# Hybrid block on eight cores: another order at the end of the plain tiles, slabs split earlier, nine raw slots in place of three

**Profile.** The page is one execution under the profiler, slowest core; times in us unless marked ns, Lnnn a source line. Parts: engine busy times, 40 slices in busy tenths (PEclk is TensorE's granted clock), DMA queues, the critical chain, the costliest instruction groups (busy, mean ns, idle before and its releaser), DMA issues.

```text
span 909.7 us, 12351 instructions; the slowest of 8 cores (902.5 to 909.7 us)
## 1 busy us (share of the span) xinstructions
PE 850.6 (94%) x4924; PEld 791.6 (87%) x4924; DVE 667.6 (73%) x959; ACT 396.8 (44%) x490; POOL 55.7 (6%) x43
## 2 busy tenths in 40 slices
PE   3999399999999999999999799999999998889896
PEld 3999399999999999999999789988987787866665
DVE  4889555887668666775777746868999977967776
ACT  5434213334214313341342334463225687676665
POOL 3300000000000000000002411100000022000000
PEclk9999799999999999999999899999999999999999
DMA  8220312213112321131123035565322557888994
GB/s 247 77 94 1 93 47 93 93 47 130 55 48 93 101 75 49 55 139 48 47 93 139 19 121 183 178 225 186 134 98 93 176 188 253 289 273 307 312 311 158
DMA packets 20937, 122.06 MB, mean 134 GB/s; under 512 B 2448, under 2 KB 2704, under 8 KB 9104
## 3 DMA queue, kind: packets, MB, share of 16 engines
q1 hardware_dynamic: 19872, 118.80, 38.0%
q10 hardware_dynamic: 864, 1.95, 0.7%
q0 software_dynamic: 144, 0.52, 0.2%
HBM read 120.74 MB, written 0.52 MB: 133 GB/s over the span
## 4 chain that ended last, share of the span: by engine, by line
PE 69%; DVE 13%; DMA 10%; ACT 4%; issue 3%; POOL 1%; SPq 0%; DVEq 0%; ACTq 0%
PE ps L593 9%; PE ps L597 9%; PE ps L596 9%; DMA raw<-w_slabs 8%; PE ps L515 8%; PE ps L516 8%; PE ps L517 8%; PE ps L545 6%; PE ps L547 6%; PE ps L549 6%; DVE w_lo L1352 4%; ACT w_hi L1047 2%; DMA x_t<-x_in 2%; DVE raw L1384 1%; DVE w_lo L1343 1%
## 5 line engine op out<-in xcount | busy, mean ns | idle before, releaser
L1352 DVE TENSOR_TENSOR w_lo<-raw,w_hi 128x1024 fp32r<-128x1024 f32 x154 | 187.1, 1240 | 58.1 <-ACT w_hi L1047 57.6
L1047 ACT ACTIVATE w_hi<-raw 128x1024 fp32r<-128x1024 f32 x154 | 158.1, 1055 | 129.4 <-PE ps L515 82.9
L1033 ACT ACTIVATE w_hi<-raw 128x1024 fp32r<-128x1024 f32 (+1 forms) x109 | 100.7, 928 | 179.7 <-PE ps L545 77.1
L1343 DVE TENSOR_TENSOR w_lo<-raw,w_hi 128x1024 fp32r<-128x1024 f32 (+1 forms) x109 | 116.9, 1077 | 53.2 <-ACT w_hi L1033 52.7
L545 PE MATMUL ps<-f_hi,w_hi 128*128 128x352 f32 x352 | 115.2, 328 | 16.9 <-DVE x_t L1540 14.7
L547 PE MATMUL ps<-f_lo,w_hi 128*128 128x352 f32 x352 | 114.9, 327 | 0.0
L593 PE MATMUL ps<-h_hi,w_hi 128*128 128x352 f32 x288 | 92.9, 323 | 0.0
L596 PE MATMUL ps<-h_lo,w_hi 128*128 128x352 f32 x288 | 92.9, 322 | 0.0
L597 PE MATMUL ps<-h_hi,w_lo 128*128 128x352 f32 x288 | 92.9, 322 | 0.0
L549 PE MATMUL ps<-f_hi,w_lo 128*128 128x352 f32 x352 | 86.4, 327 | 0.0
L545 PEld LDWEIGHTS ps<-f_hi,w_hi 128*128 128x128 f32 x352 | 67.5, 192 | 17.5 <-DVE x_t L1540 15.0
(11 more groups left out here) (199 smaller groups left out, 1654.0 us busy)
## 6 DMA issues: line engine op xcount, KB each, us to landing
raw<-w_slabs SPq DMA_DIRECT2D x92, 1024.0 KB, 6.0
raw<-w_slabs SPq DMA_DIRECT2D x18, 768.0 KB, 4.8
raw<-w_slabs SPq DMA_DIRECT2D x18, 256.0 KB, 3.3
x_t<-x_in ACTq DMA_DIRECT2D x5, 352.0 KB, 13.5
x_t<-x_in SPq DMA_DIRECT2D x3, 352.0 KB, 13.1
raw<-w_slabs SPq DMA_DIRECT2D x2, 512.0 KB, 8.0
dist<-dists SPq DMA_DIRECT2D x1, 640.0 KB, 7.2
gain_row<-final_gain POOLq DMA_DIRECT2D x1, 512.0 KB, 4.5
```

Of the source, the lines that this page charges most:

```text
L1047: a.activation(ring_slab(w_hi, s), raw_slab(s), ACT.Copy).then_inc(slab_rounded, 1)
L1343: v.tensor_tensor(ringed(w_lo, first, n, wide), staged(d, at, n, wide), ringed(w_hi, first, n, wide).bitcast(F32), ALU.subtract).then_inc( ...
L1352: v.tensor_tensor(ring_slab(w_lo, s), raw_slab(s), ring_slab(w_hi, s).bitcast(F32), ALU.subtract).then_inc(slab_split, 1)
```

**Old kernel.**

| what | us |
|---|---|
| measured, median of 2 runs | 918.73 (913.75 to 923.71) |
| the profiled execution | 911.45 |
| its span on the slowest core (all cores 902.5 to 909.7) | 909.7 |
| PE busy | 850.6 (94%) |
| DVE busy | 667.6 (73%) |
| ACT busy | 396.8 (44%) |
| POOL busy | 55.7 (6%) |

**Task.**

```python
x = x + 0.5 * swiglu_ffn(rmsnorm(x, ffn1_norm), w_gate1, w_up1, w_down1)   # D_FF = 2816
h = rmsnorm(x, mix_norm)
u_conv, q, k, v, g_conv, g_attn = split(h @ w_in)                           # D_MODEL = 1024
y_conv = layernorm_silu(depthwise_conv31(glu(u_conv))) @ conv_w_out
attn   = three groups of 4 heads, (window, dilation) = (128,1), (512,4), (2048,16),
         ALiBi bias, merged by their softmax denominators
x = x + (sigmoid(g_conv) * y_conv + sigmoid(g_attn) * (attn @ attn_w_out)) @ w_o
x = x + 0.5 * swiglu_ffn(rmsnorm(x, ffn2_norm), w_gate2, w_up2, w_down2)
return rmsnorm(x, final_norm)                                               # x: 1 x 1024 x 1024, float32
```

**Modification.** Forms: the form B11 is made from `squares2` in place of a spare of `raw`, ahead of the rest of B21 and T4, and the last two forms are finished between the first updates of `x_t` of chunk 0. The load of tile 4 waits for form T4 only, that of tile 5 for B22. In chunk 0 the weight sums for tile 4 move from j = 0 to j = 3 and those for tile 5 from j = 4 to j = 5, the splitting of tile 4's granules begins at j = 3, and PE starts three down products ahead of the last hidden tile in place of two. Slabs: the first mixer slabs are rounded and split between the down updates of the last chunk. Slots: loads from number 31 on have two more raw slots, from 43 one more, and from 48 three more; they lie where forms, values and gates are dead by then. The bytes loaded and the products are the same.

```diff
--- before.py
+++ after.py
@@ -144,6 +144,22 @@
 N_RAW = 3
 N_W = RING // 2
+EXTRA_FROM = ((S_V[0][3] + N_W) // 2 + N_RAW, (S_CONV + N_W) // 2 + N_RAW + 2, (S_WO + N_W) // 2 + N_RAW + 3)
+EXTRA_SLOTS = ((3, 4), (5,), (6, 7, 8))
+SLOT, LAST_IN_SLOT, LOAD_NUMBER = [], [], []
+_free = list(range(N_RAW))
+for _d in range(N_DMAS):
+    for _at, _slots in zip(EXTRA_FROM, EXTRA_SLOTS):
+        if _d == _at:
+            _free = list(_slots) + _free
+    _slot = _free.pop(0)
+    _free.append(_slot)
+    _before = [_e for _e in range(_d) if SLOT[_e] == _slot]
+    SLOT.append(_slot)
+    LAST_IN_SLOT.append(_before[-1] if _before else None)
+    LOAD_NUMBER.append(len(_before) + 1)
+N_SLOTS = N_RAW + sum(len(_slots) for _slots in EXTRA_SLOTS)
 X_BEFORE = (0, 4, 6, 7)
 V_NORM1, V_MIX, V_NORM2, V_LNG, V_LNB, V_DWB = range(0, 48, 8)
@@ -218,16 +234,21 @@
             n_hi = alloc("n_hi", [P, KT, P], F32R, attention)
             n_lo = alloc("n_lo", [P, KT, P], F32R, attention)
-            alloc("attention_rest", [P, 2 * KT * TOKENS - KEYS - 2 * D_MODEL - 2 * SLOTS * P - 2 * KT * P], F32, attention)
+            late_raw = alloc("late_raw", [P, 2, 2 * SLAB], F32, attention)
+            alloc("attention_rest", [P, 2 * KT * TOKENS - KEYS - 2 * D_MODEL - 2 * SLOTS * P - 2 * KT * P - 4 * SLAB], F32,
+                  attention)
             v_tok = [alloc(f"v_tok{g}", [P, BLOCKS[g], SLOTS * P], F32, attention) for g in range(GROUPS)]
             x_own = alloc("x_own", [P, D_MODEL], F32, attention)
             dist = alloc("dist", [P, KEYS], F32, attention)
             y = alloc("y", [P, KT, P], F32, attention)
         with ExitStack() as second:
-            alloc("attention_place", [P, KEYS + 2 * D_MODEL + 2 * SLOTS * P + 2 * KT * P], F32, second)
+            last_raw = alloc("last_raw", [P, 3, 2 * SLAB], F32, second)
+            alloc("attention_place", [P, 2 * KT * TOKENS - 6 * SLAB], F32, second)
             f2_hi = alloc("f2_hi", [P, FT, P], F32R, second)
             f2_lo = alloc("f2_lo", [P, FT, P], F32R, second)
+            alloc("x_own_place", [P, sum(BLOCKS) * SLOTS * P + D_MODEL - 2 * FT * P], F32, second)
+            later_raw = alloc("later_raw", [P, 2 * SLAB], F32, second)
         alloc("h_place", [P, 2 * KT * TOKENS + 24 * PART])
@@ -311,7 +332,7 @@
         YC_BANK, TURN_BANK, WO_BANK = (5, 6, 7, 2), (3, 4, 3, 4), (0, 1, 5, 6)
         HIDDEN_BANKS, DOWN_BANKS = ((7, 2), (0, 1)), (5, 6)
-        slab_loaded = [sem(f"slab_loaded{i}") for i in range(N_RAW)]
+        slab_loaded = [sem(f"slab_loaded{i}") for i in range(N_SLOTS)]
         first_landed = sem("first_landed")
         load_landed = [sem(f"load_landed{i}") for i in range(2)]
         granule_rounded, granule_split, granule_used = sem("granule_rounded"), sem("granule_split"), sem("granule_used")
@@ -369,9 +390,18 @@
         def flat(ap):
             return ap.rearrange("p a b -> p (a b)")
+        def raw_slot(d):
+            n = SLOT[d]
+            if n < N_RAW:
+                return flat(raw[:, 4 * n:4 * n + 4, :])
+            if n < N_RAW + 2:
+                return late_raw[:, n - N_RAW, :]
+            if n == N_RAW + 2:
+                return later_raw[:, :]
+            return last_raw[:, n - N_RAW - 3, :]
         def raw_slab(s):
-            at = 4 * (s // 2 % N_RAW) + 2 * (s % 2)
-            return flat(raw[:, at:at + 2, :])
+            return raw_slot(s // 2)[:, s % 2 * SLAB:(s % 2 + 1) * SLAB]
         def ring_slab(w, s):
             at = (G_END + 2 * s) % RING
@@ -404,7 +434,12 @@
         def form_lo(n):
             return form(n, h_lo, t_lo)
-        FORM_SPARE = {FORM_T1: 0, FORM_T3: 1, FORM_T2: 0, FORM_B21: 1, FORM_T4: 0, FORM_B11: 1, FORM_B22: 0}
+        row_temp = squares2[:, :, :].rearrange("p a (h t) -> p (a h) t", h=2)
+        def form_temp(n):
+            if n == FORM_B11:
+                return row_temp
+            return spare({FORM_T1: 0, FORM_T3: 1, FORM_T2: 0, FORM_B21: 1, FORM_T4: 0, FORM_B22: 1}[n])
         block = ctx.enter_context(nc.Block())
@@ -427,7 +462,10 @@
                     sp.wait_ge(granule_split, sum(LOADS[d - 2]))
                 if LOADS[d][1] == STAGE:
-                    if d in (D_TILE[PLAIN], D_TILE[PLAIN] + 1):
+                    if d == D_TILE[PLAIN]:
+                        sp.wait_ge(form_ready, FORM_T4 + 1)
+                    elif d == D_TILE[PLAIN] + 1:
                         sp.wait_ge(form_ready, FORM_B22 + 1)
                     sp.dma_start(flat(staged(d, 1, 1)), w_slabs[d][:, 0:GRANULE]).then_inc(load_landed[d % 2], 16)
@@ -442,9 +480,19 @@
                     sp.wait_ge(granule_split, sum(LOADS[min(N_LOADS - 2 + d, N_LOADS - 1)]))
                 else:
-                    sp.wait_ge(slab_split, 2 * (d - N_RAW) + 2)
-                at = 4 * (d % N_RAW)
-                sp.dma_start(flat(raw[:, at:at + 4, :]), w_slabs[N_LOADS + d]).then_inc(slab_loaded[d % N_RAW], 16)
+                    if d == EXTRA_FROM[0]:
+                        sp.wait_ge(v_ready, sum(BLOCKS))
+                    if d == EXTRA_FROM[1]:
+                        sp.wait_ge(n_ready, 1)
+                    if d == EXTRA_FROM[2]:
+                        sp.wait_ge(yc_gated, 4)
+                        sp.wait_ge(ya_gated, 2)
+                    if LAST_IN_SLOT[d] is not None:
+                        sp.wait_ge(slab_split, 2 * LAST_IN_SLOT[d] + 2)
+                sp.dma_start(raw_slot(d), w_slabs[N_LOADS + d]).then_inc(slab_loaded[SLOT[d]], 16)
                 if d == 2 * N_RAW:
                     sp.wait_ge(product_ready, 7 * (FT - PLAIN))
@@ -616,6 +664,9 @@
                 pe.wait_ge(t5_made, n + 1)
                 product(part_bank(b + 3), g + 6, FORM_B22, True, True)
+            def early(n):
+                return 3 if n == 2 else 2
             def down_part(c, j, first_f, end_f):
                 n, b, g = CHUNKS[c], B_DOWN[c] + 2 * j, G_DOWN[c] + j
                 if first_f == 0:
@@ -624,7 +675,7 @@
                 for f in range(first_f, end_f):
                     pe.wait_ge(f_ready, FIRST_TILE[c] + f + 1)
                     first, end = both_parts(b, g, f, (f_hi[:, f], f_lo[:, f]), f == 0, f == n - 1)
-                    if f == (n - 1 if j == 1 else 0):
+                    if f == (n - 1 if 1 <= j < early(n) else 0):
                         first.then_inc(granule_used, 1)
                 if end_f == n:
                     end.then_inc(down_ready, 1)
@@ -635,11 +686,11 @@
                         plain_tile(i)
                     else:
                         seven_products(i)
-                down_part(c, 0, 0, n - 1)
-                down_part(c, 1, 0, n - 1)
-                down_part(c, 0, n - 1, n)
-                down_part(c, 1, n - 1, n)
-                for j in range(2, KT):
+                for j in range(early(n)):
+                    down_part(c, j, 0, n - 1)
+                for j in range(early(n)):
+                    down_part(c, j, n - 1, n)
+                for j in range(early(n), KT):
                     down_part(c, j, 0, n)
             def value_slab(g, j, banks):
@@ -1038,7 +1089,7 @@
                 split_to(G_END)
                 for s in range(done[0], min(n, N_SLABS)):
                     d = s // 2
-                    act.wait_ge(slab_loaded[d % N_RAW], 16 * (d // N_RAW + 1))
+                    act.wait_ge(slab_loaded[SLOT[d]], 16 * LOAD_NUMBER[d])
                     if s >= N_W:
                         act.wait_ge(slab_used, s - N_W + 1)
@@ -1071,7 +1122,7 @@
             a.activation(parts(rstd[:, :]), pair(B_TILE[0] + 4), ACT.Sqrt, bias=eps[:, :]).then_inc(rooted, 1)
             def round_form(n):
-                a.activation(form_hi(n), spare(FORM_SPARE[n]), ACT.Copy).then_inc(form_rounded, 1)
+                a.activation(form_hi(n), form_temp(n), ACT.Copy).then_inc(form_rounded, 1)
             def round_hidden1(i):
                 act.wait_ge(hid_made, i + 1)
@@ -1133,6 +1184,7 @@
                     if c == len(CHUNKS) - 1:
                         act.wait_ge(down_added, KT * c + j + 1)
                         square(1, j)
+                        split_until((j + 1) // 2 + 1)
             at_slab(S_V[2][1])
@@ -1386,7 +1438,7 @@
             def rest_of_form(n):
                 dve.wait_ge(form_rounded, n + 1)
-                v.tensor_tensor(form_lo(n), spare(FORM_SPARE[n]), form_hi(n).bitcast(F32), ALU.subtract).then_inc(form_ready, 1)
+                v.tensor_tensor(form_lo(n), form_temp(n), form_hi(n).bitcast(F32), ALU.subtract).then_inc(form_ready, 1)
             def second_half_forms(k0):
@@ -1434,14 +1486,10 @@
                 v.tensor_tensor(f_lo[:, i], hid, f_hi[:, i].bitcast(F32), ALU.subtract).then_inc(f_ready, 1)
+            dve.wait_ge(f_ready, PLAIN)
+            normalise(row_temp, 0, 4, first_part)
             rest_of_form(FORM_B21)
             rest_of_form(FORM_T4)
-            dve.wait_ge(form_ready, FORM_B21 + 1)
-            normalise(spare(1), 0, 4, first_part)
```

(21 more changed lines are left out.)

**Effect.** New time over old: 0.9486, so faster.

The changed kernel takes 868.02 us (median of 11 runs) against 914.17 us (median of 10 runs of the kernel before): the ratio is 0.9486, with a 95% interval of 0.9462 to 0.951.

What follows compares the result with a forecast made beforehand. The prediction took TensorE to bound most of the span, except at three places. Savings of 17, 5 and 15 us, 37 in sum, off the profiled 911.45 gave 874, raised to 877 for the higher measured median; range 865 to 893.

Steps and rivals of the forecast that it cites:

- The three stalls that were named: TensorE not bounding: end of plain tiles, 17 us; between first FFN and mixer, 5 us; loads from about 800 us, 15 us.
- the 3 us between the profiled execution and the median before: Whole kernel: the measured median before lies above the profiled 911.45 us, so the forecast went from 874 to 877.
- The early stall: End of plain tiles: PE's 14.7 us wait for x_t and the half clock behind it go, 17 us.
- The middle stall: Between first FFN and mixer: splits moved into DVE and ACT gaps between the last updates save 5 us.
- the 4.32 us of the prediction's row: Between first FFN and mixer: 4.32 us in which no slab is split, then 0.43 us matmuls at the slow clock.
- The loads: From about 800 us: bandwidth nearly used up, so six more slots help mostly by fetching ahead, 15 us.
- The strongest way to the other side: Extra slots give nothing, early stall returns at j = 3 behind the same load, only middle gap closes; about 908 us.

**Why the prediction was right, and where two of its steps were not.**

**The outcome.** 868 us was measured against a forecast of 877 and a range of 865 to 893. The three stalls that were named are the three that went, and each came back when its part of the change was undone. The gain of 46 us was underrated by 9. By the stages of the two profiled executions (means of the eight cores), the stretch up to the mixer's norm gave 24.2 us where 22 were forecast, the mixer 1.5 where nothing was, and the rest 16.3 where 15 were: 5 us of the 9. The cores lay 7.2 us apart and now lie 2.1 apart, which gives the slowest core nearly 2 us more. The last 2 us are a matter of reckoning: the forecast carried the 3 us between the profiled execution and the median before over to the changed kernel, where they are 0.4.

**The main cause** is that TensorE no longer waits in three places: for the first updates of `x_t` after the plain tiles, for the first split slabs of the mixer, and for the loads of the second FFN. Taken out of the changed kernel one at a time they cost 24.1 us (three raw slots in place of nine, 892.1 us), 20.1 us (the order of forms, sums and updates in chunk 0 as before, 888.1 us) and 8.8 us (no slabs split between the last down updates, 876.8 us). The three add up to 53 us, more than the 46 us of the change (50 against 47 by the ratios). On core 1 the first two parts add up in their stage, 16.9 and 7.8 us against a gain of 24.1. The excess is in the slots: with the other two parts in place, three slots make the last stage 126.6 us on core 1, where it was 123.8 in the kernel before. Why is open.

**The early stall: right.** The prediction had 17 us: DVE works in order, and the first update of `x_t` stood behind weight sums that waited for a load of 8.28 us; PE idled 14.7 us behind it (11.5 to 14.7 on the eight cores) and then ran at half the clock. With that part undone the kernel took 20.1 us more, 16.0 to 19.2 in this stage by core, and the wait returned with 13.9 us on the slowest core. With only the sums put back ahead of the first update the kernel took 877.2 us, 9.2 more: the place of the sums in DVE's order is 40 to 46% of this part. About 1 us comes from the third early down product. The code gives it to chunks of two hidden tiles, that is to the second chunk and not to chunk 0 as the description of the change has it; there PE's wait for the last hidden tile, at 144 us, fell from 2.2 to 1.2 us, and it is 2.2 again with the whole part undone. The rest comes from the forms finished between updates and from the load of tile 4, which leaves at 90.8 to 92.5 us in place of 96.5 to 98.5; these two were not separated. With the sums alone put back PE idled 5.5 us, and its clock was at 0.51 of 2.4 GHz in the mean of 100 to 104 us, which is the lower level, 1.2 GHz; its next matmuls of 352 columns started 0.29 us apart. The Trainium skill, page "TensorE: Matmul & The Clock Gate", section "What's actually happening", has the half rate as the default that activity lifts; the trace agrees, since the full clock came back while PE worked on without a gap.

**The middle stall: right mechanism, term mis-sized.** The prediction had 5 us for the stretch between the first FFN and the mixer in which no slab was split. Without the early splits the kernel took 8.8 us more, 7.8 in this stage on core 1. Counted out from that trace: 0.90 us of the last update, 4.31 us without a split slab, and 12 matmuls that took 5.4 us (501.45 to 506.84) where they take 2.8 at 0.23 to 0.24 each, 2.6 us more: 7.8 together. The term that was mis-sized is what stands around the 4.32 us of the prediction's row: it took under 1 us for it, although it named the slow matmuls, and it is 3.5.

**The loads: a wrong step.** The prediction said that with the DMA engines busy at 0.91 of the time the bandwidth is nearly used up, so that more slots help mostly by what is fetched ahead, 15 us. The last stage fell by 16.3 us in the mean of the cores, close to that; with about half of the mechanism missing, the close number is luck. In the second FFN the rate rose from 303 GB/s (mean of the cores, 800 to 880 us, before) to 342 (770 to 840 us, after). That was half of this part. With all nine slots but never more than two loads in flight the rate was 301 GB/s and the time 880.8 us, 12.8 more than the changed kernel. The stock, that is what lies loaded ahead, was the other half: 880.8 is 11.2 us under the 892.1 us of three slots, at nearly the same rate. One extra slot, which gives one more load in flight and hardly any stock, brought 333 GB/s and 879.6 us. So both are needed for 868. The busy share was the wrong witness: it stood at 0.96 with 301 to 306 GB/s and at 1.00 with 342. The right one was the queue: of three slots one is being split, and a load came about every 3.4 us and took 6.8 to 7.1, so two were in flight.

The Trainium skill, page "HBM Reference", section "Specifications (TRN2)", gives about 358 GB/s to each core when both cores of a pair stream. The trace agrees with it as a bound: 341 to 343 GB/s on all eight cores after the change, and 291 to 317 before it. An estimate from that page's figure, 1.05 MB at 358 GB/s, is 2.9 us a load; the loads before came every 3.4 us.

**Where the gain of the loads ends.** In the second FFN after the change PE is busy for 45.00 of 45 us between 795 and 840 us, with the same 498 matmuls in the last stage as before (109.1 us on core 1, 123.8 before). By this row more slots would not shorten that stretch, which was not tried; it is TensorE's own work now.

**The strongest way to the other side** (no gain from the slots, and TensorE stalled again behind the weight sums, now ahead of the fourth update; about 908 us) did not occur: the sums ahead of the fourth update began without idle time on DVE, and PE had 127 matmuls between 100 and 120 us, where on the slowest core it had 35.

**What to carry to other kernels.**

An engine that works in order must not be handed an operation that waits for a load ahead of one that frees a buffer for TensorE: look in the timeline for the last thing before TensorE's longest wait and ask what stood in front of it in its own engine. Where a stream of 1 MB loads sets the time, count the loads in flight (time to landing over the interval between landings) before calling the bandwidth used up; here two gave 301 GB/s, one slot more 333, and nine slots 342. Raw buffers do two things, depth and stock, and a run that limits the loads in flight but keeps the buffers tells them apart; memory that is dead by then serves for both.

**What the runs showed of the hardware.**

The busy share of the DMA engines says little of the bandwidth left: 0.94 at 289 GB/s (core 5, three slots), 0.96 at 301 (two in flight), 1.00 at 342. With three slots in the changed kernel, cores 4 and 5 of the profiled execution had a mean clock of 0.82 and 0.81 in the second FFN, while core 0, at nearly the same share of PE busy (74.4 and 74.3 of 80 us), kept 1.00. The lower clock came and went between executions of that kernel: in the mean of the whole span the clock was 0.976 and 0.975 on cores 4 and 5 in this one, 0.974 and 0.976 on cores 2 and 3 in another, and 0.99 or more on every core in the other two. All four took 891.1 to 893.2 us. What set it off was not tried.
